# A mixture-of-experts layer on one core: experts visited alternately by size, the last weight piece split at another place, and a fourth raw buffer

## The chip, the cores and the metric

The kernel runs on one core of a Trainium2 chip. The metric is the device time of one execution in microseconds (us). TensorE does the matmuls, VectorE and ScalarE the elementwise work, GpSimd the gathers and scatters by index, and SyncE issues most of the transfers between HBM and the on-chip memory (SBUF). Each engine works through its own program in order and meets the others at semaphores.

## The reference, cut to what matters

One decoder layer for 2048 tokens of width 1024: a state-space mixer, then a mixture of experts, then a final RMSNorm. The change touches the mixture of experts only:

```python
gates = (g_gate * e_gate).reshape(-1)                 # two experts per token, of 32
expert_id = (g_idx * EXPERTS_PER_GROUP + e_local).reshape(-1)
counts = jnp.bincount(expert_id, length=N_EXPERTS)
padded = ((counts + ROW_BLOCK - 1) // ROW_BLOCK) * ROW_BLOCK    # ROW_BLOCK = 128
...
def expert_block(args):
    xb, e = args                                      # 128 rows of tokens, one expert
    return (jax.nn.silu(xb @ w1[e]) * (xb @ w3[e])) @ w2[e]
...
out = jnp.zeros((n, d), f32).at[row_token].add(yr * row_gate[:, None])
```

Each expert has w1 and w3 of 1024 x 512 and w2 of 512 x 1024 in float32, 6 MB together. The order in which the experts are visited is free: each block's rows go back to their own tokens.

## The kernel before, in words

There are three parts, with a barrier between them: `build_mixer` (the mixer and, at its end, the routing), `build_experts`, and `build_combine` (the weighted sum and the last norm). The change touches the end of the first and the second.

**Routing** runs on VectorE as one chain, in which each operation waits for the one before (`link`). TensorE adds up the counts over all tokens (L1106 to L1108). VectorE then makes the number of 128-row blocks of each expert (`rt_nb`, L837 to L839), its running sum (L841), the slot of each token (L844 to L854), and one-hot rows (L858 to L862), with which TensorE builds the table of rows (L1113, 64 matmuls). While that runs, VectorE makes four words for each block (L866 to L874): its expert, whether an expert ends there, whether two experts later the first pieces are due (`freed`), and whether a multi-block expert ends there (`multi`). TensorE brings them into `blk` (L1119, L878), from which every engine loads them into registers.

**Experts.** Expert 0 comes first, then 1, up to 31. Every expert has at least one block. With these inputs the 32 experts have, in their order, 1 1 1 2 2 2 1 1 1 1 1 2 2 2 2 3 2 2 2 1 1 2 2 and then nine times 1 blocks: 46 blocks, of which 19 are experts of one block, 12 of two, one of three. A block's time on TensorE is one `step`: TensorE multiplies 128 gathered rows by pieces 0 to 3 (w1 and w3, two chunks each), and in the same step, between pieces 2 and 3, multiplies the hidden rows of the block before by pieces 4 and 5 (w2) of that block's expert.

The weights of an expert come in six pieces of 1 MB. A piece goes through three stages:

- SyncE loads it into one of three raw buffers in turn (`load_piece`, two transfers of 512 KB, L1173 and L1177). Piece n waits until piece n - 3 has been split.
- ScalarE rounds it to the high half (`high`, L1325), VectorE subtracts to get the low half (`low`, L1418). Both go into one of 8 slots of a ring.
- TensorE multiplies three times for each product (high by high, high by low, low by high).

Piece n takes the ring slot of piece n - 8, so it can be split only when that one has been used. This fixes the places of the splits in the step, which is written out by hand, and its order is the order in which ScalarE and VectorE work. In step g, with expert e for block g:

- if block g - 1 ended an expert of one block (`single`): pieces 2, 3, 4 and 5 of e are split in this step, where `first` of the same step needs 2 and 3;
- if block g - 1 ended any expert (`new`): piece 5 of e is split late in the step, after the second half of the rows;
- if block g - 1 ended an expert (`freed`): pieces 0 and 1 of the next expert, at the end of the step;
- if block g ends an expert of several blocks (`multi`): pieces 2, 3 and 4 of the next expert.

At the start of each step ScalarE, VectorE and TensorE load such words from `blk` into registers (L1252). `rows_high` (L1331) and `hidden_high` (L1336) are ScalarE's share of the rows and hidden rows, `silu` (L1341) closes its step; `rows_low`, `hidden_low` (both L1418) and `hidden` (L1438) are VectorE's.

Of the kernel before, what the change touches and what calls it, by code (L numbers as in the profile page):

```python
# [5 lines left out]
F32 = mybir.dt.float32  # L6
F32R = mybir.dt.float32r
I32 = mybir.dt.int32
# [42 lines left out]
def build_mixer(nc, x, ln_mix, ln_ffn, w_in, lam_re, lam_im, log_dt, b_re, b_im, c_re, c_im,  # L51
# [6 lines left out]
    with ctx:  # L58
# [87 lines left out]
        rt_tot, rt_nb, rt_one, rt_be, rt_bs = rv(NE), rv(NE), rv(NE), rv(NE), rv(NE)  # L146
# [6 lines left out]
        rt_mu = rv(NE)  # L153
        rt_b1 = rv(1)
# [12 lines left out]
        free = R4[:, 1000:1000 + NBT]  # L167

# [71 lines left out]
        s_rk = sem("ranks_ready")  # L240
        s_tri = sem("routing_constants")
# [11 lines left out]
        def _(sp):  # L253
# [112 lines left out]
            for j in range(NPC):  # L366
                if j >= RAW:
                    sp.wait_ge(region.s_pL, j + 1 - RAW)
                region.load_piece(sp, weights, 0, j)

        @block.gpsimd
        def _(pool):
# [29 lines left out]
            for i in range(NT):  # L402
                if i == TAU:
# [12 lines left out]
                    nc.gpsimd.iota(zi, pattern=[[P, NBT]], base=2 * S + 1, channel_multiplier=1).then_inc(s_tri, 1)  # L416
                stat(i, ssq2, rstd2, s_sq2, s_rs2)

            for j in range(EARLY):
                pool.wait_ge(region.s_pH, j + 1)  # L420
                at = slice(2 * PC * j, 2 * PC * j + PC)
                nc.gpsimd.tensor_tensor(out=region.wL[:, at], in0=region.raw[j % RAW], in1=region.wH[:, at].bitcast(F32),
                                        op=ALU.subtract).then_inc(region.s_pL, 1)

        @block.scalar
        def _(act):
# [143 lines left out]
            for j in range(EARLY):  # L570
                act.wait_ge(region.s_raw[j % RAW], 32 * (j // RAW + 1))
                nc.scalar.activation(region.wH[:, 2 * PC * j:2 * PC * j + PC], region.raw[j % RAW],
# [3 lines left out]
        def _(dve):  # L576
# [206 lines left out]
            dve.wait_ge(s_tri, 6)  # L783
# [6 lines left out]
            link(nc.vector.tensor_copy(pf, pi))  # L790
            link(ts(rt_b1, pf, 1.0, None, ALU.add))
# [73 lines left out]
            be = rt_be  # L865
            link(ts(rt_bk, be, pf, None, ALU.is_le))  # L866
            link(red(rt_eb[:, 0:1], rt_bk, AX.X, ALU.add))
            link(ts(rt_eb[:, 0:1], rt_eb[:, 0:1], float(NE - 1), None, ALU.min))
            link(ts(rt_bk, be, rt_b1, None, ALU.is_equal))
            link(red(rt_eb[:, 1:2], rt_bk[:, 0:NE - 1], AX.X, ALU.add))  # L870
            link(red(rt_eb[:, 2:3], rt_bk[:, 0:NE - 2], AX.X, ALU.add))
            link(ts(rt_mu, rt_nb, 1.5, None, ALU.is_ge))
            link(tt(out=rt_bk, in0=rt_bk, in1=rt_mu, op=ALU.mult))
            link(red(rt_eb[:, 3:4], rt_bk[:, 0:NE - 1], AX.X, ALU.add))  # L874
# [10 lines left out]
        def _(pe):  # L885
# [218 lines left out]
            pe.wait_ge(s_tri, 6)  # L1104
# [3 lines left out]
            nc.tensor.matmul(AX2[1][:, 0:NE], ones, rt_tot, start=True, stop=True).then_inc(s_rk, 1)  # L1108
            for i in range(NT):
# [22 lines left out]
RAW, RING, NPC, PC = 3, 8, 6, 2048  # L1132
EARLY = 4
HP = 6


class Region:
# [3 lines left out]
    def __init__(self, nc, ctx):  # L1141
# [6 lines left out]
        assert AT["R7"][1] - AT["R7"][0] == RAW * PC  # L1148
        self.raw = [self.own(f"raw{j}", AT["R7"][0] + PC * j, PC, F32) for j in range(RAW)]
# [3 lines left out]
        self.s_raw = [sem(f"piece_loaded{j}") for j in range(RAW)]  # L1153
# [11 lines left out]
    def load_piece(self, sp, weights, e, j):  # L1165
# [3 lines left out]
        dst = self.raw[j % RAW].rearrange("p (k n) -> p k n", k=2)  # L1169
# [576 lines left out]
```

## Time and profile before

| | us |
|---|---|
| median of 3 runs | 2131.74 (2130.0 to 2137.38) |
| the profiled execution | 2143.81 |
| its span | 2141.8 |
| mixer and start of the routing (TensorE busy 891.19) | 0 to 1023 |
| routing chain, to the barrier | 1023 to 1095 |
| start of the experts, to the first `silu` | 1095 to 1122 |
| the 45 steps from the first to the last `silu` | 1122 to 2034.4 |
| last block's second product | 2034.4 to 2046 |
| combine | 2046 to 2141.8 |

The `silu` of ScalarE (L1341) stands once in each block, right behind the last matmul of that block's first product, so the distance between two of them is the time of a step. A row's start is in us from the start of the span. What stands in brackets is the time in which the engine was idle ahead of the instruction, and what ended it.

### The profile page before, as it was taken

The numbers are of one execution on the slowest core, as the hardware profiler recorded it, in microseconds if no ns is written. First come the engines' busy times: TensorE is split into PE (matmuls) and PEld (weight loads), VectorE is DVE, ScalarE is ACT, GpSimd is POOL, SyncE is SP. The second block draws the span as 40 slices with busy tenths as digits, with TensorE's granted clock in tenths as the row PEclk, the third lists the DMA queues.
The fourth block names the chain that finished last, engine by engine and source line by source line (L and its number), as shares of the span: only waits on it lengthen the run. The fifth ranks groups of instructions, "written<-read, shape, count | busy, mean of one in ns | idle before, by whom it ended". The sixth has DMA issues, their size and how long they took to land. (4 is left out here: it accounts for less than half of the span.)

```text
span 2141.8 us, 30225 instructions
## 1 busy us (share of the span) xinstructions
PE 1774.9 (83%) x7610; PEld 1216.8 (57%) x7611; DVE 1117.9 (52%) x1660; ACT 716.8 (33%) x804; POOL 311.0 (15%) x405
## 2 busy tenths in 40 slices
PE   6985994879999789999167999889999989988810
PEld 3444542744554555454156787778888877766610
DVE  5923777155566101111746666765545565667638
ACT  3331320221111111111225445645434454565512
POOL 2100000000000000000311131122222221211115
PEclk9998997989999899999569999999999999999955
DMA  7127202441111411110337677986656777798887
GB/s 236 35 92 148 95 13 118 138 167 60 47 42 60 147 59 50 59 59 20 137 138 271 240 262 262 320 290 231 239 176 214 256 254 245 260 317 301 279 324 322
DMA packets 152373, 373.97 MB, mean 175 GB/s; under 512 B 20864, under 2 KB 29136, under 8 KB 151280
## 3 DMA queue, kind: packets, MB, share of 16 engines
q1 hardware_dynamic: 136000, 314.38, 43.0%
q0 software_dynamic: 13872, 49.97, 6.3%
q10 hardware_dynamic: 2448, 8.91, 1.0%
q8 instruction: 33, 0.54, 0.1%
q14 instruction: 20, 0.16, 0.0%
HBM read 308.99 MB, written 64.23 MB: 174 GB/s over the span
## 5 line engine op out<-in xcount | busy, mean ns | idle before, releaser
L1418 DVE TENSOR_TENSOR split<-raw,split 128x2048 f32 (+1 forms) x188 | 430.2, 2289 | 155.2 <-ACT split L1325 137.2
L1053 PE MATMUL UP<-arena 128*128 128x512 f32 x1024 | 449.6, 597 | 9.5 <-issue 8.4
L1325 ACT ACTIVATE split<-raw 128x2048 f32 (+1 forms) x188 | 359.8, 1915 | 195.8 <-DMA raw<-in_moe_w 96.7
L1526 PE MATMUL H<-split,xH 128*128 x736 | 304.4, 414 | 65.4 <-DVE split L1418 63.6
L1053 PEld LDWEIGHTS UP<-arena 128*128 128x128 f32 x1024 | 193.8, 192 | 242.4 <-issue 241.0
L1528 PE MATMUL H<-split,xL 128*128 x736 | 295.7, 402 | 0.0
L1527 PE MATMUL H<-split,xH 128*128 x736 | 294.6, 400 | 0.0
L904 PE MATMUL UP<-arena 128*128 128x512 f32 x512 | 223.9, 596 | 0.0
L1526 PEld LDWEIGHTS H<-split,xH 128*128 128x128 f32 x736 | 142.4, 194 | 102.6 <-issue 75.7
L754 DVE SCALAR_TENSOR_TENSOR arena<-arena,UP 128x512 f32<-128x512 f32 x32 | 22.0, 687 | 329.8 <-ACT arena L524 328.2
L904 PEld LDWEIGHTS UP<-arena 128*128 128x128 f32 x512 | 96.8, 191 | 116.4 <-issue 115.9
L1526 PE MATMUL YB<-split,hH 128*128 (+1 forms) x368 | 150.4, 409 | 13.4 <-DVE hL L1418 12.7
L1528 PEld LDWEIGHTS H<-split,xL 128*128 128x128 f32 x736 | 142.5, 194 | 31.1
L1527 PEld LDWEIGHTS H<-split,xH 128*128 128x128 f32 x736 | 142.8, 194 | 27.6
L1527 PE MATMUL YB<-split,hH 128*128 (+1 forms) x368 | 145.3, 395 | 0.0
L1528 PE MATMUL YB<-split,hL 128*128 (+1 forms) x368 | 145.2, 394 | 0.0
L392 POOL TENSOR_SCALAR stats<-stats 128x1 f32<-128x1 f32 x32 | 9.1, 286 | 918.6 <-ACT arena L529 641.9
L1418 DVE TENSOR_TENSOR xL<-XB,xH 128x512 fp32r<-128x512 f32 x94 | 64.6, 687 | 140.9 <-ACT xH L1331 128.7
L1331 ACT ACTIVATE xH<-XB 128x512 fp32r<-128x512 f32 x94 | 55.8, 593 | 181.7 <-PE XB L1522 113.4
L734 DVE TENSOR_TENSOR M<-A,arena 128x128 f32<-128x128 f32 x256 | 99.6, 389 | 17.0 <-DVE arena L739 8.6
L1279 POOL COPY idx<-token 128x1 int32 (+1 forms) x48 | 36.6, 763 | 454.1 <-PE XB L1522 414.9
L739 DVE TENSOR_TENSOR arena<-arena 128x64 f32 x256 | 70.0, 274 | 37.2 <-DVE arena L737 1.3
(234 smaller groups left out, 1902.5 us busy)
## 6 DMA issues: line engine op xcount, KB each, us to landing
raw<-in_moe_w SPq DMA_DIRECT2D x384, 512.0 KB, 4.7
arena<-in_x SPq DMA_DIRECT2D x32, 512.0 KB, 4.3
arena<-y_d SPq DMA_DIRECT2D x32, 512.0 KB, 18.4
arena<-W_d SPq DMA_DIRECT2D x16, 512.0 KB, 3.3
arena<-in_ssm_w_out SPq DMA_DIRECT2D x2, 4096.0 KB, 13.4
arena<-T_d SPq DMA_DIRECT2D x16, 512.0 KB, 3.6
arena<-G_d SPq DMA_DIRECT2D x32, 256.0 KB, 4.1
h_d<-arena SPq DMA_DIRECT2D x16, 512.0 KB, 2.9
```

The costliest lines, as they stand in the source:

```text
L734: tt(out=M4[:, :, :, :], in0=A4[:, :, :, :], in1=old.unsqueeze(1).broadcast_to([P, 2, 2, PR]), op=ALU.mult).then_inc(s_sc, 1)
L739: tt(out=new, in0=new, in1=T2, op=ALU.add).then_inc(s_sc, 1)
L754: nc.vector.scalar_tensor_tensor(out=sg[:, f], in0=sg[:, f], scalar=1.0, in1=UP[nh][:, 0:BK], op0=ALU.add, op1=ALU.mult).then_inc(s_g1, 1)
L904: last = nc.tensor.matmul(UP[i % 2][:, BK * nh:BK * nh + BK], hT[i % 2][:, P * k:P * k + P], w_in_sb[:, k, BK * nh:BK * nh + BK], start=(k ...
L1053: last = nc.tensor.matmul(UP[nh][:, BK * vg:BK * vg + BK], hT[i % 2][:, P * k:P * k + P], w[:, D * vg + BK * nh:D * vg + BK * nh + BK], st ...
L1279: nc.gpsimd.tensor_copy(idx[j][:, :], token[:, bass.ds(x, 1)]).then_inc(s_idx, 1)
L1325: nc.scalar.activation(out, raw[j % RAW][:, :], ACT.Copy).then_inc(s_pH, 1)
L1331: nc.scalar.activation(xH[j][:, BK * half:BK * half + BK], XB[:, :], ACT.Copy).then_inc(s_xH, 1)
L1418: sub = lambda out, a, h: nc.vector.tensor_tensor(out=out, in0=a, in1=h.bitcast(F32), op=ALU.subtract)
L1526: nc.tensor.matmul(out, aH, wH[:, at], start=start, stop=False)
L1527: nc.tensor.matmul(out, aH, wL[:, at], start=False, stop=False)
L1528: return nc.tensor.matmul(out, aL, wH[:, at], start=False, stop=stop)
```

## The change

Three things are edited together.

1. **Order of the experts.** VectorE makes a key of 32 x blocks + (31 - expert) for each expert (expert 0 gets 4096 more and stays first), ranks the keys, and puts rank r at the position where a fixed pattern has r: 0, 16, 8, 24, 4, 20, 12, 28, 2, 18, 10, 26, 6, 22, 14, 30, 1, 17 and so on. Two small matmuls on TensorE broadcast the result. With these inputs the block counts in the order of the visit become 1 1 2 1 2 1 2 1 2 1 2 1 2 1 1 1 3 1 2 1 2 1 2 1 2 1 2 1 2 1 1 1. SyncE loads the number of the next expert into a register ahead of its six pieces. The four words of each block are now made ahead of the one-hot rows, since the expert's place must be known first.
2. **Piece 5.** If block g - 1 ended an expert of several blocks, piece 5 of e is split at the start of step g, ahead of the rows; after an expert of one block it stays where it was.
3. **Four raw buffers** in one tensor (the fourth lies over the upper half of R6), with a semaphore for each of the six pieces; the address of a buffer is worked out in a register. Piece n waits until piece n - 4 has been split. Piece 3 of the first expert waits for the last router matmul instead of a split.

```diff
             for j in range(NPC):
+                if j == RAW - 1:
+                    sp.wait_ge(s_hn, NT)
+                    sp.wait_ge(s_lg, NT)
                 if j >= RAW:
                     sp.wait_ge(region.s_pL, j + 1 - RAW)
-                region.load_piece(sp, weights, 0, j)
+                region.load_piece(sp, weights, 0, j, 0)
...
             link(ts(rt_nb, rt_ci, 1.0, None, ALU.max))
+            link(stt(out=rt_key, in0=rt_nb, scalar=float(NE), in1=rt_kb, op0=ALU.mult, op1=ALU.add))
+            link(tt(out=rt_kd, in0=rt_kn, in1=ident[:, 0:NE].unsqueeze(1).broadcast_to([P, 2, NE]), op=ALU.mult))
+            link(red(rt_kc, rt_kd, AX.X, ALU.add))
+            link(ts(rt_gt, rt_key, rt_kc[:, 1:2], None, ALU.is_gt))
+            link(red(rt_rk, rt_gt, AX.X, ALU.add))
+            link(ts(rt_pos, rt_R, rt_rk, None, ALU.is_equal))
+            link(ts(rt_po[:, 0, :], rt_pos, rt_kc[:, 0:1], None, ALU.mult))
+            link(ts(rt_po[:, 1, :], rt_pos, pf, None, ALU.mult))
+            dve.sem_inc(s_or, 1)
             link(nc.vector.memset(rt_one, 1.0))
-            link(nc.vector.tensor_tensor_scan(rt_be, rt_one, rt_nb, 0.0, ALU.mult, ALU.add))
-            link(tt(out=rt_bs, in0=rt_be, in1=rt_nb, op=ALU.subtract))
-
+            dve.wait_ge(s_on, 1)
+
+            link(nc.vector.tensor_copy(rt_on.rearrange("p v e -> p (v e)"), AX2[1][:, P:P + 2 * NE]))
+            link(nc.vector.tensor_tensor_scan(rt_be, rt_one, rt_nbo, 0.0, ALU.mult, ALU.add))
+            link(tt(out=rt_bs, in0=rt_be, in1=rt_nbo, op=ALU.subtract))
+            link(tt(out=rt_gt, in0=rt_pos, in1=rt_bs, op=ALU.mult))
+            link(red(rt_rk, rt_gt, AX.X, ALU.add))
+            link(ts(rt_dg, ident[:, 0:NE], rt_rk, None, ALU.mult))
+            dve.sem_inc(s_or, 1)
...
+            link(nc.vector.tensor_copy(blk[:, WORDS * NBT + 1:WORDS * NBT + 1 + NE], rt_ord[0:1, :]))
+            dve.wait_ge(s_on, 2)
+
+            link(nc.vector.tensor_copy(rt_bs, AX2[1][:, 2 * P:2 * P + NE]))
...
+            pe.wait_ge(s_or, 1)
+            nc.tensor.matmul(AX2[1][:, P:P + 2 * NE], ones[0:NE, :], rt_po[0:NE].rearrange("p v e -> p (v e)"),
+                             start=True, stop=True).then_inc(s_on, 1)
+            pe.wait_ge(s_or, 2)
+            nc.tensor.matmul(AX2[1][:, 2 * P:2 * P + NE], ones[0:NE, :], rt_dg[0:NE, :], start=True, stop=True).then_inc(s_on, 1)
...
-RAW, RING, NPC, PC = 3, 8, 6, 2048
+RAW, RING, NPC, PC = 4, 8, 6, 2048
 EARLY = 4
+RAW_AT = AT["R7"][1] - RAW * PC
...
+    def raw_piece(self, n):
+
+        at = ((n + 1) % RAW) * PC
+        return self.raw[:, at:at + PC] if isinstance(at, int) else self.raw[:, bass.ds(at, PC)]
+
+    def load_piece(self, sp, weights, e, j, place):
 
         w1, w3, w2 = weights
         row = bass.ds(e, 1)
-        dst = self.raw[j % RAW].rearrange("p (k n) -> p k n", k=2)
+        dst = self.raw_piece(NPC * place + j).rearrange("p (k n) -> p k n", k=2)
...
             with sp.Fori(0, NE - 1) as i:
+                e = word(sp, i + (WORDS * NBT + 2), NE - 1)
                 for j in range(NPC):
                     sp.wait_ge(s_pL, NPC * i + (NPC + j + 1 - RAW))
-                    region.load_piece(sp, weights, i + 1, j)
+                    region.load_piece(sp, weights, e, j, i + 1)
...
-                act.wait_ge(s_raw[j % RAW], 32 * (2 * e + j // RAW + 1))
+                act.wait_ge(s_raw[j], 32 * e + 32)
                 slot = 2 * ((NPC * e + j) % RING)
                 out = wH[:, bass.ds(slot * PC, PC)] if not isinstance(slot, int) else wH[:, slot * PC:slot * PC + PC]
-                nc.scalar.activation(out, raw[j % RAW][:, :], ACT.Copy).then_inc(s_pH, 1)
+                nc.scalar.activation(out, region.raw_piece(NPC * e + j), ACT.Copy).then_inc(s_pH, 1)
...
-                    single = new - word(act, 3 * NBT + g - 1, 1)
+                    ended = word(act, 3 * NBT + g - 1, 1)
+                    single = new - ended
                     freed = word(act, 2 * NBT + g - 1, 1)
                     with act.If(single > 0):
                         high(e, 2)
+                        act.nop()
+                    with act.If(ended > 0):
+                        high(e, 5)
                         act.nop()
                 rows_high(g + 1, 1 - j, 0, not peeled)
...
-                    with act.If(new > 0):
+                    with act.If(single > 0):
                         high(e, 5)
                         act.nop()
```

ScalarE in a step of the experts (second half of the loop's body), from the wait of the split of piece 2 to the high half of the first half of the rows (xH). `raw_51` is a raw buffer. Before:

```order
L1325 ISA [waits piece_loaded2]
L1325 REGISTER_ALU
L1325 ACTIVATE split<-raw_51 128x2048
L1363 UNCONDITIONAL_BRANCH
L1328 ISA
L1331 ACTIVATE xH_6365<-XB 128x512 [waits first_product,rows_transposed]
```

The same place now:

```order
L1375 ISA [waits piece_loaded2]
L1375 ISA
L1375 ACTIVATE split<-raw 128x2048
L1414 UNCONDITIONAL_BRANCH
L1417 COMPARE_AND_BRANCH
L1372 ISA
L1375 ISA [waits piece_loaded5]
L1375 ISA
L1375 ACTIVATE split<-raw 128x2048
L1417 UNCONDITIONAL_BRANCH
L1378 ISA
L1381 ACTIVATE xH_6410<-XB 128x512 [waits first_product,rows_transposed]
```

A second branch with a split of piece 5 now stands between the split of piece 2 and the rows; VectorE has the same pair of branches ahead of its `rows_low`.

VectorE in the routing, from the block counts to the slots of the tokens. Before:

```order
L839 TENSOR_SCALAR arena<-arena 128x32 [waits dve_chain]
L840 MEMSET arena 128x32 [waits dve_chain]
L841 SCALAR_TENSOR_TENSOR arena<-arena 128x32 [waits dve_chain]
L842 TENSOR_TENSOR arena<-arena 128x32 [waits dve_chain]
L844 SCALAR_TENSOR_TENSOR arena<-arena,AX 128x512 [waits dve_chain]
```

Now, from the same place to the running sum (L871):

```order
L857 TENSOR_SCALAR arena<-arena 128x32 [waits dve_chain]
L858 SCALAR_TENSOR_TENSOR arena<-arena 128x32 [waits dve_chain]
L859 TENSOR_TENSOR arena<-arena,ident 128x64 [waits dve_chain]
L860 TENSOR_REDUCE arena<-arena 128x2 [waits dve_chain]
L861 TENSOR_SCALAR arena<-arena 128x32 [waits dve_chain]
L862 TENSOR_REDUCE arena<-arena 128x1 [waits dve_chain]
L863 TENSOR_SCALAR arena<-arena 128x32 [waits dve_chain]
L864 TENSOR_SCALAR arena<-arena 128x32 [waits dve_chain]
L865 TENSOR_SCALAR arena<-arena 128x32 [waits dve_chain]
L867 MEMSET arena 128x32 [waits dve_chain]
L870 COPY arena<-AX 128x64 [waits expert_order_ready,dve_chain]
L871 SCALAR_TENSOR_TENSOR arena<-arena 128x32 [waits dve_chain]
```

Between the counts (L839, now L857) and the slots (L844, now L892) stood 3 operations; now there stand 26: the same three, 14 new ones, and the 9 of the words (L879 to L887), which stood behind the one-hot rows before. Three more new operations stand at the start of the chain.

## Rows read from the trace of the kernel before

**Rows 1.** Window of the 45 steps: us, busy (instructions) of each engine, PEclk, DMA share, GB/s

```profile
1122.00:2034.40 912.40, 835.48 (x3780) 677.08 (x3778) 560.13 (x409) 472.20 (x410) 202.48 (x267) 0.98 0.74 260
```

**Rows 2.** Windows: five steps after one-block experts; 17 steps in multi-block experts

```profile
1304.00:1418.30 114.30, 97.56 (x422) 78.26 (x421) 83.27 (x55) 69.86 (x56) 21.52 (x30) 0.94 0.92 321
1418.30:1727.00 308.70, 303.94 (x1429) 250.12 (x1428) 164.45 (x133) 139.31 (x133) 78.69 (x102) 1.00 0.63 221
```

**Rows 3.** Timeline of ScalarE: ten of the 46 silu instructions

```profile
1121.94 0.60 ACT L1341 ACTIVATE sil<-H 128x512 f32<-128x512 f32 x1 [0.85 <-PE H L1528]
...
1193.21 0.58 ACT L1341 ACTIVATE sil<-H 128x512 f32<-128x512 f32 x1
...
1267.74 0.60 ACT L1341 ACTIVATE sil<-H 128x512 f32<-128x512 f32 x1 [0.18 <-PE H L1528]
...
1286.22 0.60 ACT L1341 ACTIVATE sil<-H 128x512 f32<-128x512 f32 x1 [1.99 <-PE H L1528]
...
1304.00 0.60 ACT L1341 ACTIVATE sil<-H 128x512 f32<-128x512 f32 x1 [0.17 <-PE H L1528]
...
1418.26 0.60 ACT L1341 ACTIVATE sil<-H 128x512 f32<-128x512 f32 x1
...
1727.04 0.60 ACT L1341 ACTIVATE sil<-H 128x512 f32<-128x512 f32 x1 [0.18 <-PE H L1528]
...
1774.90 0.58 ACT L1341 ACTIVATE sil<-H 128x512 f32<-128x512 f32 x1
...
1849.37 0.60 ACT L1341 ACTIVATE sil<-H 128x512 f32<-128x512 f32 x1 [0.18 <-PE H L1528]
...
2034.38 0.60 ACT L1341 ACTIVATE sil<-H 128x512 f32<-128x512 f32 x1 [1.98 <-PE H L1528]
```

**Rows 4.** Timeline of TensorE: matmuls that began behind a wait

```profile
1312.70 0.49 PE L1526 MATMUL H<-split,xH 128*128 x1 [2.38 <-DVE split L1418]
...
1428.42 0.49 PE L1526 MATMUL YB<-split,hH 128*128 x1 [0.64 <-DVE hL L1418]
...
1735.75 0.49 PE L1526 MATMUL H<-split,xH 128*128 x1 [2.38 <-DVE split L1418]
...
1749.88 0.49 PE L1526 MATMUL H<-split,xH 128*128 x1 [2.15 <-DVE split L1418]
...
1858.08 0.49 PE L1526 MATMUL H<-split,xH 128*128 x1 [2.38 <-DVE split L1418]
...
1871.11 0.49 PE L1526 MATMUL H<-split,xH 128*128 x1 [1.05 <-DVE split L1418]
```

**Rows 5.** Windows behind two of these waits (PEclk is the number before DMA share)

```profile
1312.00:1320.00 8.00, 7.29 (x27) 5.92 (x28) 6.80 (x6) 4.79 (x5) 1.40 (x3) 0.79 0.87 301
1858.00:1866.00 8.00, 7.85 (x35) 6.40 (x36) 6.08 (x5) 4.48 (x4) 3.01 (x3) 1.00 0.89 308
```

**Rows 6.** Timeline of ScalarE: splits in the steps from 1286.22 and from 1849.37

```profile
1296.29 1.91 ACT L1325 ACTIVATE split<-raw 128x2048 f32 x1
...
1853.36 1.92 ACT L1325 ACTIVATE split<-raw 128x2048 f32 x1 [3.39 <-issue]
...
1863.78 1.92 ACT L1325 ACTIVATE split<-raw 128x2048 f32 x1 [1.60 <-DMA raw<-in_moe_w]
```

**Rows 7.** Page, part 5: the subtraction that makes low halves (VectorE)

```profile
L1418 DVE TENSOR_TENSOR split<-raw,split 128x2048 f32 (+1 forms) x188 | 430.2, 2289 | 155.2 <-ACT split L1325 137.2
```

**Rows 8.** Page, part 6: the weight transfers

```profile
raw<-in_moe_w SPq DMA_DIRECT2D x384, 512.0 KB, 4.7
```

**Rows 9.** Timeline, routing: TensorE's answer to VectorE, and the words

```profile
1065.04 0.31 PE L1108 MATMUL AX<-arena 128*128 128x32 f32 x2
...
1065.38 0.19 DVE L837 TENSOR_SCALAR arena<-AX 128x32 int32<-128x32 f32 x1 [4.03 <-PE AX L1108]
...
1080.84 0.23 DVE L866 TENSOR_SCALAR arena<-arena 128x32 f32<-128x32 f32 x1
...
1082.67 0.19 DVE L874 TENSOR_REDUCE arena<-arena 128x1 f32<-128x31 f32 x1
```

More of the change, by code:

```diff
@@ L153, in build_mixer @@
         rt_mu = rv(NE)
+        rt_kn, rt_kd, rt_on, rt_po = rv(2, NE), rv(2, NE), rv(2, NE), rv(2, NE)
+        rt_kb, rt_gt, rt_pos, rt_dg, rt_R = rv(NE), rv(NE), rv(NE), rv(NE), rv(NE)
+        rt_kc = rv(2)
+        rt_rk = rv(1)
+        rt_nb, rt_key, rt_nbo, rt_ord = rt_kn[:, 0, :], rt_kn[:, 1, :], rt_on[:, 0, :], rt_on[:, 1, :]
         rt_b1 = rv(1)
@@ L240, in build_mixer @@
         s_rk = sem("ranks_ready")
+        s_or = sem("expert_keys_sorted")
+        s_on = sem("expert_order_ready")
         s_tri = sem("routing_constants")
@@ L416, in _ @@
                     nc.gpsimd.iota(zi, pattern=[[P, NBT]], base=2 * S + 1, channel_multiplier=1).then_inc(s_tri, 1)
+                    for b in range(4):
+                        nc.gpsimd.iota(spread[:, EG * b:EG * b + EG], pattern=[[4, 2], [8, 2], [16, 2]],
+                                       base=b // 2 + 2 * (b % 2), channel_multiplier=0).then_inc(s_tri, 1)
                 stat(i, ssq2, rstd2, s_sq2, s_rs2)
@@ L421, in _ @@
                 at = slice(2 * PC * j, 2 * PC * j + PC)
-                nc.gpsimd.tensor_tensor(out=region.wL[:, at], in0=region.raw[j % RAW], in1=region.wH[:, at].bitcast(F32),
+                nc.gpsimd.tensor_tensor(out=region.wL[:, at], in0=region.raw_piece(j), in1=region.wH[:, at].bitcast(F32),
                                         op=ALU.subtract).then_inc(region.s_pL, 1)
@@ L790, in _ @@
             link(nc.vector.tensor_copy(pf, pi))
+            link(nc.vector.tensor_copy(rt_R, spread))
+            link(ts(rt_kb, iof[:, 0:NE], -1.0, float(NE - 1), ALU.mult, ALU.add))
+            link(ts(rt_kb[:, 0:1], rt_kb[:, 0:1], 4096.0, None, ALU.add))
             link(ts(rt_b1, pf, 1.0, None, ALU.add))
@@ new lines, in _ @@
+            link(nc.vector.tensor_tensor_scan(rt_be, rt_one, rt_nbo, 0.0, ALU.mult, ALU.add))
[4 more added lines that the diff above has]
+            dve.sem_inc(s_or, 1)
+            be = rt_be
+            link(ts(rt_bk, be, pf, None, ALU.is_le))
+            link(red(rt_eb[:, 0:1], rt_bk, AX.X, ALU.add))
@@ new lines, in _ @@
+            link(ts(rt_eb[:, 0:1], rt_eb[:, 0:1], float(NE - 1), None, ALU.min))
+            link(ts(rt_bk, be, rt_b1, None, ALU.is_equal))
+            link(red(rt_eb[:, 1:2], rt_bk[:, 0:NE - 1], AX.X, ALU.add))
+            link(red(rt_eb[:, 2:3], rt_bk[:, 0:NE - 2], AX.X, ALU.add))
+            link(ts(rt_mu, rt_nbo, 1.5, None, ALU.is_ge))
+            link(tt(out=rt_bk, in0=rt_bk, in1=rt_mu, op=ALU.mult))
+            link(red(rt_eb[:, 3:4], rt_bk[:, 0:NE - 1], AX.X, ALU.add))
+            link(nc.vector.tensor_copy(blk[:, WORDS * NBT + 1:WORDS * NBT + 1 + NE], rt_ord[0:1, :]))
@@ L863, in _ @@
                    op=ALU.is_equal).then_inc(s_oh, 1)
[L865 to L874, printed above, removed]
             dve.sem_inc(s_rt, 1)
@@ L1103, in _ @@
             pe.wait_ge(s_rt, 4)
-            pe.wait_ge(s_tri, 6)
+            pe.wait_ge(s_tri, 10)
             pe.wait_ge(s_lc, NT)
@@ L1145, in __init__ @@
         self.nc, self.base = nc, base
-        assert AT["R7"][1] - AT["R7"][0] == RAW * PC
-        self.raw = [self.own(f"raw{j}", AT["R7"][0] + PC * j, PC, F32) for j in range(RAW)]
+        assert AT["R7"][1] - AT["R7"][0] == (RAW - 1) * PC
+        self.raw = self.own("raw", RAW_AT, RAW * PC, F32)
         split = self.own("split", 0, 2 * RING * PC, F32R)
@@ L1152, in __init__ @@
         sem = lambda name: ctx.enter_context(nc.semaphore(name))
-        self.s_raw = [sem(f"piece_loaded{j}") for j in range(RAW)]
+        self.s_raw = [sem(f"piece_loaded{j}") for j in range(NPC)]
         self.s_pH = sem("pieces_high")
@@ L1458, in step @@
                     new = word(dve, NBT + g - 1, 1)
-                    single = new - word(dve, 3 * NBT + g - 1, 1)
+                    ended = word(dve, 3 * NBT + g - 1, 1)
+                    single = new - ended
                     freed = word(dve, 2 * NBT + g - 1, 1)
@@ L1462, in step @@
                         low(e, 2)
+                        dve.nop()
+                    with dve.If(ended > 0):
+                        low(e, 5)
                         dve.nop()
@@ L1480, in step @@
                 if not peeled:
-                    with dve.If(new > 0):
+                    with dve.If(single > 0):
                         low(e, 5)
```

22 lines of the change are left out of this document (11 added, 11 removed).

## The prediction

> **What bounds the kernel now.** I read first the window of the steps: from the first to the last `silu` the experts take 912.4 of 2141.8 us, with TensorE busy for 835.5 us and the DMA engines for 0.74 of the time [rows 1]. On the mean neither is full, so the next view splits this stage. In the five steps from 1304 DMA is busy for 0.92 and moves 321 GB/s, while TensorE has 16.7 us without work; in the 17 steps from 1418.3 TensorE is busy for 303.9 of 308.7 us and DMA for 0.63 [rows 2]. The five are steps that follow a one-block expert, the 17 belong to experts of several blocks. So the bound changes with the size of the expert.
>
> The `silu` marks give each kind of step its price [rows 3]:
>
> - A step that follows a one-block expert (I call it S). There are 18, in four runs: 1193.21 - 1121.94 = 71.27 (3 steps), 1418.26 - 1304.00 = 114.26 (5), 1774.90 - 1727.04 = 47.86 (2), 2034.38 - 1849.37 = 185.01 (8). Sum 418.4, mean 23.2 us.
> - The first step that follows an expert of several blocks (M): 1304.00 - 1286.22 = 17.78 us. There are 13.
> - A further block of the same expert (B): 1286.22 - 1267.74 = 18.48 us. There are 14.
>
> The new order has the same numbers of S, M and B, since each step is named by the expert before it and only the last expert has nothing behind it. The order by itself removes no step; it can only change what one costs. That is why I price S, M and B one by one, not the experts.
>
> **What S consists of.** The waits of TensorE show two things. In S it waits 2.38 us for the split of piece 2, each time, to 1735.75 and to 1858.08, and this is not a late transfer: ScalarE starts that split 3.99 us behind its `silu` mark (1853.36 against 1849.37) after 3.39 us marked "issue", in which it loads the step's words; the split takes it 1.92 us and VectorE 2.29 us [rows 3, 4, 6, 7]. The change leaves the words and this chain where they are, so the 2.38 us stay. The second part is transfers: TensorE waits 2.15 us to 1749.88 and 1.05 us to 1871.11 for piece 0 of the next expert, behind splits that ScalarE begins late (piece 5 waited 1.60 us for its transfer) [rows 4, 6]. Up to that second wait the two steps took 1749.88 - 2.15 - 1727.04 = 20.69 and 1871.11 - 1.05 - 1849.37 = 20.69 us. With the 0.18 us by which a punctual `silu` begins behind TensorE, an S whose transfers are on time costs 20.9 us.
>
> **The change, part by part.**
>
> *Transfers.* With three buffers the load of piece n starts when piece n - 3 has been split, lands 4.7 us later in the median [rows 8], and ScalarE is already there. With four it starts one split earlier, about 3 us. After an expert of several blocks, piece 5 was split 10.1 us behind the mark (1296.29 against 1286.22 [rows 3, 6]); now it can start at 4.0, and the load that it releases starts 6 us earlier. Alternation puts an M in front of 13 of the 18 S; in the old order only three stand behind an M. So those 13 begin with pieces 2 and 3 in the buffers. Their late part vanishes: 20.9 us. I add 0.1 us for the second branch and the address in a register (no row shows it; from nothing to 0.3, I take the low side, since loading five words takes only 3.39 us). I add 0.3 us for TensorE's clock: behind the wait to 1312.70 the granted clock is 0.79 over 8 us (the lower level of 1.2 GHz for about 3.4 of them, so 1.7 us lost); behind the equal wait to 1858.08 it stays at 1.00 [rows 4, 5]. The trace has five such waits of 2.38 us, of which three are shown, and one was followed by a drop, so 1.7/5. **S costs 21.3 us in 13 places.**
>
> The other five are two at the start, two in the middle and the last one. The first four stand in runs, and in those a step needs 6 pieces of 1.05 MB and 1 MB of rows, 7.3 MB; at 321 to 340 GB/s that is 21.6 to 22.9 us, from which the extra buffer takes a part once: 22.0 each. The last keeps its 20.4. Sum: 13 x 21.3 + 4 x 22.0 + 20.4 = 385.3 us, **33.1 us less** than 418.4.
>
> *M gets dearer.* ScalarE and VectorE work in order. Piece 5 now stands ahead of the rows and of the hidden rows in M, as the pieces of the next expert already stand ahead of the hidden rows in B. What that costs B is the wait of TensorE for the low half of the hidden rows: 0.64 us to 1428.42 [rows 4]. In M the split starts about 4.0 us behind the mark and leaves VectorE at about 8.6; rows and hidden rows follow to about 9.9, and TensorE wants them at 9.3. So I take 0.64 + 0.1 for the branch: 13 x 0.75 = **9.8 us more**. The bounds are nothing (the hidden rows pass in the gap) and 1.5 us a step.
>
> By the Trainium skill, "TensorE: Matmul & The Clock Gate", section "Architectural detail: the array is 16× 32×32, not 1× 128×128", ScalarE and VectorE take their queue strictly first in, first out; by that rule the split delays all behind it, as in my sum, and if an engine could pass it the 9.8 us would be nothing. The trace agrees, with VectorE's hidden rows behind its split.
>
> *B stays.* Its chain is unchanged; behind an S its VectorE starts some tenths later. 14 x 0, bounds -3 and +7 us.
>
> *Routing.* The chain of VectorE has no cover: the other engines wait for the tables. Each of its small operations costs (1082.67 - 1080.84)/8 = 0.23 us [rows 9]. Three new ones at the start, 14 between counts and slots, and the 9 of the words, which lay under TensorE's 64 matmuls before and lie on the path now: 26 x 0.23 = 5.9. One trip to TensorE and back is exposed (the second is covered by the words): 0.34 us from the matmul's start to VectorE [rows 9], and as much for the way there, 0.7. **6.6 us more.** Bounds 5 and 9.
>
> *Nothing else.* SyncE's load of the expert's number lies ahead of a wait for a split. The start of the experts waits for the gathers and the first splits, not for the fourth buffer. The third part, combine, is untouched.
>
> **The sum.** -33.1 + 9.8 + 6.6 = -16.7 us. The profiled execution took 2143.8 us and would take 2127.1; it lies 12 us above the median of 2131.7, so the median becomes **2115**.
>
> **The rivals.**
>
> *More is gained.* M hides its split, and the runs of S cost 21.3 too: 9.8 + 2.8 us more, and with no drop of the clock 3.9 more: 2098. For it speaks that ScalarE and VectorE are only half busy in this stage (472 and 560 of 912 us [rows 1]); against it the 0.64 us that B pays. Chance 0.17.
>
> *The clock eats it.* TensorE now meets a pause in each S and each M. If each of the 13 S with its 2.38 us is followed by 3.4 us at 1.2 GHz, as behind 1312.70 [rows 5], they cost 22.7 instead of 21.3: 18 us, and the time is 2133, no change. Against it: four of five such pauses had no drop. Chance 0.15. The Trainium skill says in the same page, section "HAM oscillation — how this bites in real kernels", that gaps in the matmuls which recur can send the clock to half each time; that is this rival.
>
> *The transfers stay late.* The change then doesn't do what it says: S keeps 23.2, and M and routing still cost 16.4: 2148, slower. For it: 0.92 of DMA in the five steps. Against: in a trio of S, B and M the load is 2 experts and 3 blocks, 15.7 MB in about 59 us, 266 GB/s, and 321 have been moved [rows 2]. Chance 0.08.
>
> *Slower by one wait.* Piece 5 of M is asked for 6 us sooner than before. If it is not yet in its buffer, ScalarE stands in front of the rows, and TensorE behind them. Each us costs 13; from 1.3 us a step the gain is gone, and at 2.5 us more the time is 2147. Against it: piece 5's load now starts at the split of piece 1, a whole step or more before M. Chance 0.07.
>
> **How the numbers follow.** My forecast, with its neighbours from 2104 to 2126, has 0.53. A measurement tells about 0.3% from no change, 6.4 us. Faster: 0.53, less 0.03 at its upper edge, the 0.17, and a part of the clock's case: 0.70. Within 0.3%: 0.16. Slower: 0.14. The range leaves out part of the best case and the two slow ones: 2096 to 2134.
>
> **What would show it.** In the new trace: S marks 21 to 21.6 us apart with the wait of 2.4 us for piece 2 in each, and hardly any wait of ScalarE for weights behind an M; M at 18.5 with a wait of TensorE for the hidden rows; B at 18.5 to 18.8; the routing 6 to 7 us longer before the first gather; 46 `silu` within about 890 us. I am wrong if S stays above 22.5 (transfers or clock), or if M goes beyond 19.3.

## The result, and the profile after

The changed kernel takes 2148.35 us (median of 4 runs, 2145.81 to 2150.82), the kernel before 2130.94 beside it: the ratio is 1.0075, with a 95% interval of 1.005 to 1.01. I had forecast 2115, between 2096 and 2134, and gave "slower" 0.14. The change costs 17.4 us where I expected a gain of 16.7. A few executions, two of the kernel before and one of a variant (raw4_old), took 7% longer or about twice as long, and the ratios leave them out.

I set the trace of the new kernel against two of the kernel before, the one shown ahead of the prediction and a second execution (called before_again). First the window of the 45 steps, with the same columns as in [rows 1]; after:

```profile
1117.60:2038.60 921.00, 838.97 (x3780) 676.46 (x3778) 557.48 (x409) 467.82 (x409) 220.22 (x267) 0.97 0.72 256
```

and before_again:

```profile
1116.70:2015.80 899.10, 829.84 (x3780) 672.65 (x3778) 559.64 (x409) 472.27 (x409) 216.26 (x267) 0.98 0.74 263
```

The steps grew by 8.6 us against [rows 1] and by 21.9 against the second execution, with the same instructions on TensorE and VectorE. The marks of `silu` (a mark is the start of one) give this by kind of step (means, sums in brackets):

| | S (18) | M (13) | B (14) | 45 steps |
|---|---|---|---|---|
| before, as in [rows 1, 3] | 23.24 (418.4) | 17.77 (231.0) | 18.79 (263.0) | 912.4 |
| before_again | 22.72 (408.9) | 17.77 (231.1) | 18.51 (259.1) | 899.1 |
| forecast | 21.4 (385.3) | 18.5 (240.8) | 18.79 (263.0) | 889.1 |
| after | 21.92 (394.6) | 20.14 (261.9) | 18.90 (264.6) | 921.0 |

S became cheaper, but M became dearer by 2.36 us, three times the forecast. ScalarE's timeline of the new kernel shows one M (1303.40 to 1323.30) and one S (to 1345.74); compare [rows 3, 6]:

```profile
1303.40 0.60 ACT L1391 ACTIVATE sil<-H 128x512 f32<-128x512 f32 x1 [1.99 <-PE H L1586]
1308.59 1.92 ACT L1375 ACTIVATE split<-raw  x1 [4.60 <-issue]
1310.41 0.58 ACT L1381 ACTIVATE xH<-XB 128x512 fp32r<-128x512 f32 x1
...
1323.30 0.60 ACT L1391 ACTIVATE sil<-H 128x512 f32<-128x512 f32 x1 [0.19 <-PE H L1586]
1327.55 1.92 ACT L1375 ACTIVATE split<-raw  x1 [3.66 <-issue]
...
1345.74 0.60 ACT L1391 ACTIVATE sil<-H 128x512 f32<-128x512 f32 x1 [0.19 <-PE H L1586]
```

In M the split of piece 5 starts 5.19 us behind the mark (5.18 in the mean of 13), in S the split of piece 2 starts 4.25 behind it. VectorE follows in that M with the low half of the weights, then of the rows (xL), then of the hidden rows (hL):

```profile
1311.00 2.29 DVE L1472 TENSOR_TENSOR split<-raw,split  x1 [6.28 <-ACT split L1375]
1313.21 0.68 DVE L1472 TENSOR_TENSOR xL<-XB,xH 128x512 fp32r<-128x512 f32 x1
1313.81 0.68 DVE L1472 TENSOR_TENSOR hL<-HB,hH 128x512 fp32r<-128x512 f32 x1
```

and TensorE, whose matmul ahead of the first row ended at 1312.51, waits there, then again in the S:

```profile
1313.95 0.66 PE L1580 MATMUL XB<-ident,xg 128*128 128x128 f32 x4 [1.44 <-DVE xL L1472]
1314.81 0.49 PE L1584 MATMUL YB<-split,hH 128*128 x1 [0.20 <-issue]
...
1332.45 0.49 PE L1584 MATMUL H<-split,xH 128*128 x1 [2.73 <-DVE split L1472]
```

So the wait in M is not for the hidden rows, as I had it. TensorE's transposes of the next rows go into XB, and XB is free only when VectorE has made xL from it. The table of TensorE's waits over the steps (in total, times, longest); after:

```profile
PE H L1584 <- DVE split L1472: 47.9, 18, 3.1
PE XB L1580 <- DVE xL L1472: 18.6, 13, 2.0
PE YB L1584 <- DVE hL L1472: 12.4, 13, 1.3
PE YB L1584 <- issue: 2.8, 13, 0.2
```

before_again:

```profile
PE H L1526 <- DVE split L1418: 57.6, 34, 4.0
PE YB L1526 <- DVE hL L1418: 9.7, 14, 2.5
PE HB L1554 <- DVE hm L1438: 0.6, 1, 0.6
PE XB L1522 <- DVE xL L1418: 0.2, 1, 0.2
```

Two things are to be seen. The waits for a split fell from 34 to 18, one per S: the second wait of S, for the late pieces, is gone, and only the one for piece 2 is left. And a new wait stands in each M, 18.6 us in all. The page has the same from ScalarE's side; before_again, then after:

```profile
L1325 ACT ACTIVATE split<-raw 128x2048 f32 (+1 forms) x188 | 359.8, 1915 | 195.3 <-DMA raw<-in_moe_w 96.3
```

```profile
L1375 ACT ACTIVATE split<-raw (+1 forms) x188 | 359.4, 1913 | 239.9 <-issue 124.3
...
raw<-in_moe_w SPq DMA_DIRECT2D x384, 512.0 KB, 4.5
```

ScalarE no longer waits for a weight transfer in the steps (96.3 us, 75 times, in before_again). A load of 512 KB still lands in 4.5 us, so the transfers are not faster but earlier. What is left of the price of S is seen in the windows of two of its steps (PEclk is the number before DMA share), and the third row is one of the two longest M:

```profile
1384.56:1405.49 20.93, 18.35 (x85) 14.87 (x85) 16.58 (x12) 13.81 (x12) 6.43 (x6) 1.00 0.89 316
1323.30:1345.74 22.44, 19.71 (x85) 15.94 (x85) 16.66 (x12) 13.81 (x11) 4.85 (x6) 0.92 0.85 301
1485.47:1507.14 21.67, 19.88 (x85) 15.68 (x84) 7.63 (x7) 8.40 (x8) 1.44 (x4) 0.92 0.36 132
```

The first S keeps the granted clock at 1.00 and takes 20.93 us; in the second the clock falls to its lower level (1.2 GHz) for a while and it takes 22.44 with the same work. 12 of the 18 S and 2 of the 13 M look like the latter. The kernel before had such falls too, in 11 of the 18 S of its first profile and in none of its M. Two of these S, in a row:

```profile
1304.00:1326.03 22.03, 19.65 (x85) 15.87 (x84) 16.56 (x11) 13.96 (x11) 4.88 (x6) 0.92 0.95 329
1326.03:1349.18 23.15, 20.61 (x89) 16.52 (x89) 16.75 (x12) 14.04 (x12) 6.54 (x8) 0.93 0.93 326
```

The routing chain, from the cast of the expert numbers to the first instruction behind the barrier; before_again, then after:

```profile
1021.19 0.23 DVE L787 CAST arena<-arena 128x128 f32<-128x128 int32 x1 [7.04 <-ACT arena L544]
...
1088.95 0.20 DVE L1445 TENSOR_SCALAR token<-rows 128x68 int32<-128x68 int32 x1 [0.54 <-PEq L58]
```

```profile
1016.25 0.23 DVE L802 CAST arena<-arena 128x128 f32<-128x128 int32 x1 [7.03 <-ACT arena L559]
...
1090.98 0.20 DVE L1499 TENSOR_SCALAR token<-rows 128x68 int32<-128x68 int32 x1 [0.54 <-PEq L58]
```

It takes 74.73 us against 67.76: 7.0 more. The whole difference of the spans of these two executions, 2144.6 - 2123.4 = 21.2 us, is then: S -14.3, M +30.8, B +5.5, routing +7.0, from there to the first `silu` -1.1, the end behind the last `silu` -1.6, and the mixer, which the change does not touch, -4.9 (its end is the start of the cast).

### The profile page after: what moved, and what is told of

The parts are those of the page before. It is cut to its first block and busy times, and to the rows that moved or that the text cites. A ratio compares the mean times of both kernels' runs of the same rounds, so it can differ in the third digit from the quotient of the medians.

```text
span 2144.6 us, 31030 instructions
## 1 busy us (share of the span) xinstructions
PE 1772.8 (83%) x7614; PEld 1213.4 (57%) x7615; DVE 1119.5 (52%) x1677; ACT 712.2 (33%) x804; POOL 329.5 (15%) x409
## 5 line engine op out<-in xcount | busy, mean ns | idle before, releaser
L1472 DVE TENSOR_TENSOR split<-raw,split (+1 forms) x188 | 430.2, 2289 | 255.0 <-ACT split L1375 245.1
L1375 ACT ACTIVATE split<-raw (+1 forms) x188 | 359.4, 1913 | 239.9 <-issue 124.3
L1341 POOL COPY odx<-rows 128x1 int32 x46 | 70.1, 1523 | 286.1 <-DVE yo L1497 286.1
L1329 POOL COPY idx<-token 128x1 int32 (+1 forms) x48 | 22.0, 458 | 459.6 <-PE XB L1580 413.8
```

Of the source, the lines that this page charges most:

```text
L1329: nc.gpsimd.tensor_copy(idx[j][:, :], token[:, bass.ds(x, 1)]).then_inc(s_idx, 1)
L1341: nc.gpsimd.tensor_copy(odx[j][:, :], rows[:, bass.ds(y, 1)]).then_inc(s_odx, 1)
L1375: nc.scalar.activation(out, region.raw_piece(NPC * e + j), ACT.Copy).then_inc(s_pH, 1)
L1472: sub = lambda out, a, h: nc.vector.tensor_tensor(out=out, in0=a, in1=h.bitcast(F32), op=ALU.subtract)
```

## The experiments

Each was timed beside the kernel before on its own chip. "M" and "S" are means from the marks of its profile. before_again is the kernel before unchanged, in one profiled execution:

> The kernel before, profiled once more. The first profile of it lasted 2143.8 us where its other runs took 2131, and its mixer, which no edit touches, ended 11 us later than that of the changed kernel. If that is chance of one execution, this profile ends the mixer near 1016 us and lasts about 2131; if it belongs to the program, the mixer ends at 1027 again.

It took 2125.35 us, 18.5 less than the first profile, 13.3 of it in the steps, all in S and B. So the baseline of S from one execution is uncertain by 0.5 us a step; M is 17.77 in both.

**Which part costs?** Three kernels, against the changed one.

order_only keeps the sorted order and its routing, and has three raw buffers and the old place of piece 5:

```diff
-RAW, RING, NPC, PC = 4, 8, 6, 2048
+RAW, RING, NPC, PC = 3, 8, 6, 2048
...
-                    with act.If(ended > 0):
-                        high(e, 5)
-                        act.nop()
...
-                    with act.If(single > 0):
+                    with act.If(new > 0):
                         high(e, 5)
```

> Only the order of the experts is changed; three buffers and the late split of piece 5 as before. Theory A (the early piece 5 is what made the steps M dear, the order itself helps the transfers): M back at 17.8, S at 22 instead of 23.2, routing 7 us longer, so 2131 + 7 - 18 x 1.2 = 2116 to 2126. Rival B (alternation itself costs, since each S has its pause and then the lower clock): S stays above 23, so 2136 to 2145.

late5 undoes only the last two hunks, on both engines, and keeps order and four buffers.

> The changed kernel with the split of piece 5 at its old place in every step; new order and four buffers stay. Theory A: the 13 steps M fall from 20.0 to 17.8 us, S keeps 21.9, so 2148 - 28 = 2120, at most 2126. Rival B: piece 5 late makes the transfers late again, S goes back to 23.2 and eats 23 of the 28 us: 2140 to 2145.

same_order keeps the four buffers and the early piece 5, and visits the experts in the old order with the same routing instructions:

```diff
-                        nc.gpsimd.iota(spread[:, EG * b:EG * b + EG], pattern=[[4, 2], [8, 2], [16, 2]],
-                                       base=b // 2 + 2 * (b % 2), channel_multiplier=0).then_inc(s_tri, 1)
+                        nc.gpsimd.iota(spread[:, EG * b:EG * b + EG], pattern=[[1, EG]],
+                                       base=EG * b, channel_multiplier=0).then_inc(s_tri, 1)
...
-            link(stt(out=rt_key, in0=rt_nb, scalar=float(NE), in1=rt_kb, op0=ALU.mult, op1=ALU.add))
+            link(stt(out=rt_key, in0=rt_nb, scalar=0.0, in1=rt_kb, op0=ALU.mult, op1=ALU.add))
```

> The changed kernel, but the rank and position tables are filled so that the experts keep their old order; the routing chain has the same length, and piece 5 and the four buffers are as changed. Theory A (M is dear wherever it stands; the four buffers shorten S in the runs of one-block experts only a little): 2131 + 7 + 28 - 10 = about 2156 (2148 to 2160). Rival B (the order is what costs): 2138 or less.

| | us | ratio (95%) | S | M | B | steps |
|---|---|---|---|---|---|---|
| order_only | 2118.55 | 0.9955 (0.9939 to 0.9972) | 22.17 | 17.81 | 18.45 | 888.9 |
| late5 | 2118.06 | 0.9959 (0.9944 to 0.9974) | 21.85 | 17.81 | 18.74 | 887.2 |
| same_order | 2150.02 | 1.0101 (1.0071 to 1.013) | 22.05 | 20.20 | 18.86 | 923.5 |

late5 answers it: with piece 5 back behind the rows M is 17.81 again. The steps take 33.8 us less than in the changed kernel, 30.4 of them in M, and the ratios to before differ by 1.16%, 25 us. One M of late5:

```profile
1238.82 0.60 ACT L1391 ACTIVATE sil<-H 128x512 f32<-128x512 f32 x1 [1.99 <-PE H L1580]
...
1256.63 0.60 ACT L1391 ACTIVATE sil<-H 128x512 f32<-128x512 f32 x1 [0.19 <-PE H L1580]
```

same_order pays M in the old order just as well, so the price belongs to the place of the split, not to the order.

**Does the place matter only ahead of the rows?** mid5 is the changed kernel with the early branch moved behind both the rows' first half and the hidden rows:

```diff
-                    with act.If(ended > 0):
-                        high(e, 5)
-                        act.nop()
                 rows_high(g + 1, 1 - j, 0, not peeled)
...
                     hidden_high(g - 1)
+                    with act.If(ended > 0):
+                        high(e, 5)
+                        act.nop()
```

> The changed kernel with piece 5 in the steps M neither at the start nor at its old place, but behind the first half of the rows and the hidden rows. Theory F (M costs more because ScalarE and VectorE pass the split ahead of the rows, so its place is all): M near 17.8, at most 18.3, time 2118 to 2125. Rival G (a third split chain in M costs wherever it stands before the second product): M at 19 or more, 2133 and above.

It took 2111.36 us (0.9919, 0.9891 to 0.9947), M 17.81, and piece 5 is split 6.87 us behind the mark instead of 10.09. So the early split is free once it stands behind the first half of the rows and the hidden rows. The 7 us less than late5 lie in the steps (883.8) and around them; the two ran on different chips, and I claim no gain from them.

**The early split alone.** p5_only is the kernel before with nothing but the edit of piece 5 (three buffers at fixed addresses, old order):

```diff
-                    single = new - word(act, 3 * NBT + g - 1, 1)
+                    ended = word(act, 3 * NBT + g - 1, 1)
+                    single = new - ended
...
+                    with act.If(ended > 0):
+                        high(e, 5)
+                        act.nop()
```

> The kernel before with only piece 5 of the steps M moved to their start; fixed buffer addresses, old order, three buffers. Theory H (the wait comes from the skipped branch ahead and the place in the queue): M near 20, so 2129 + 13 x 2.2 = 2157, less what S gains by earlier transfers in its three places behind an M. Rival I (the address worked out in a register is what delays the split): M at 18.5, as my sum had it: 2138.

It took 2153.55 us (1.0127, 1.009 to 1.0164), M 19.46: this edit alone costs 1.3%. Its split in M:

```profile
1281.62 0.60 ACT L1341 ACTIVATE sil<-H 128x512 f32<-128x512 f32 x1 [1.99 <-PE H L1536]
1286.59 1.92 ACT L1325 ACTIVATE split<-raw 128x2048 f32 x1 [4.37 <-issue]
1288.41 0.58 ACT L1331 ACTIVATE xH<-XB 128x512 fp32r<-128x512 f32 x1
```

It starts 4.92 us behind the mark in the mean, so the address worked out in a register is not what makes M dear: with it the split starts at 5.11 in same_order, which has the order of p5_only, and at 5.18 in the changed kernel, 0.19 and 0.26 us later.

p5_first is the changed kernel with the two branches at the start of a step exchanged, on both engines:

```diff
-                    with act.If(single > 0):
-                        high(e, 2)
-                        act.nop()
                     with act.If(ended > 0):
                         high(e, 5)
                         act.nop()
+                    with act.If(single > 0):
+                        high(e, 2)
+                        act.nop()
```

> The changed kernel with the two branches at the start of a step exchanged: piece 5 (steps M) ahead of piece 2 (steps S). If the skipped branch is a part of M's price (in M the split of piece 5 began 5.2 us behind the mark, in S that of piece 2 4.2), M falls from 20.1 to 19.2 and S rises by 0.5 to 1 us: 2148 - 12 + 13 = about 2149 (2143 to 2156). If a skipped branch costs nothing and M is dear by the place alone, M stays at 20.1 and S at 21.9: 2148, with both prices unmoved.

It took 2150.77 us (1.0087, 1.0054 to 1.0121). The split in M starts at 4.84, 0.34 earlier, and M falls to 19.55 (about 0.25 of the 0.59 us because the clock fell in none of its M); that in S starts 0.16 later and S rises to 22.34. What the one gains the other loses, 7.7 against 7.5 us in the profiles.

**The fourth buffer alone.** raw4_old is the kernel before with four buffers in one tensor, a semaphore per piece and the wait at the first load:

```diff
-RAW, RING, NPC, PC = 3, 8, 6, 2048
+RAW, RING, NPC, PC = 4, 8, 6, 2048
...
-                nc.scalar.activation(out, raw[j % RAW][:, :], ACT.Copy).then_inc(s_pH, 1)
+                nc.scalar.activation(out, region.raw_piece(NPC * e + j), ACT.Copy).then_inc(s_pH, 1)
```

> The kernel before with nothing but the four buffers and their semaphores: old order, late piece 5, no sorting in the routing. Theory C (a step behind a one-block expert has a floor of 20.9 to 22.4 us that does not come from transfers, and either the order or the fourth buffer alone reaches it): S at 22.0, M 17.8, B 18.7, and no 7 us of sorting, so 2112 to 2119 where the kernel before is at 2129. Rival D (the fourth buffer alone does not help in a run of one-block experts, since DMA is full there): S stays at 22.7, no change, 2126 to 2132.

It took 2113.14 us (0.9925, 0.9898 to 0.9953), S 21.58, M 17.77, no wait of ScalarE for a weight in the steps. The buffer alone does for S what order and buffer do together (late5 21.85), and pays no 7 us of routing. The small differences of S between the kernels with four buffers are no more than the falls of the clock in one profile each: TensorE waits 2.66 to 2.68 us in the S of all of them, and the clock fell in 7 of 18 in raw4_old and mid5 (21.58 and 21.66), 9 in late5, 12 in the changed kernel and 13 in same_order (22.05).

**What is left in S.** The split of piece 2 starts about 4 us behind the mark because five words are loaded ahead of it. words_late is late5 with two of them (`multi`, `freed`) loaded behind the first half of the rows, on both engines:

```diff
                 e = word(act, g, NE - 1)
-                multi = word(act, 3 * NBT + g, 1)
...
-                    freed = word(act, 2 * NBT + g - 1, 1)
...
                 rows_high(g + 1, 1 - j, 0, not peeled)
+                multi = word(act, 3 * NBT + g, 1)
+                if not peeled:
+                    freed = word(act, 2 * NBT + g - 1, 1)
```

> The kernel late5 (new order, four buffers, piece 5 at its old place), in which ScalarE and VectorE load only three of the five words of a step ahead of the first split, and the other two behind the first half of the rows. Theory C names those loads as the cause of the 2.4 to 2.8 us that TensorE waits for piece 2 in each S: two loads less are 1.4 us sooner, so S loses 1.3 us and most of its falls to the lower clock (0.9 us a step in the mean): 18 x 2 = 36 us off 2118, 2082 to 2100. Rival E (the wait is for the transfer or for VectorE's work of the step before): S stays at 21.9, 2118.

It took 2090.28 us (0.982, 0.9795 to 0.9845), S 20.22, M 17.81, B 18.99. One S:

```profile
1309.99 0.60 ACT L1391 ACTIVATE sil<-H 128x512 f32<-128x512 f32 x1 [0.19 <-PE H L1582]
1313.04 1.92 ACT L1375 ACTIVATE split<-raw  x1 [2.45 <-issue]
...
1330.01 0.60 ACT L1391 ACTIVATE sil<-H 128x512 f32<-128x512 f32 x1 [0.19 <-PE H L1582]
```

and the window of its steps:

```profile
1118.20:1979.50 861.30, 814.58 (x3780) 661.87 (x3778) 559.29 (x409) 469.27 (x410) 236.68 (x267) 1.00 0.75 274
```

The split starts 3.05 us behind the mark, TensorE's wait falls to 1.4 us, and the clock never falls in the steps.

words_more is the opposite, late5 with two more loads ahead of the split, whose values nobody uses:

```diff
                     freed = word(act, 2 * NBT + g - 1, 1)
+                    word(act, NBT + g - 1, 1)
+                    word(act, 2 * NBT + g - 1, 1)
```

> The kernel late5 with two more loads of words on ScalarE and VectorE at the start of each step, seven instead of five (their values are not used). Theory C: a load is 0.6 to 0.7 us, so the split of piece 2 starts at 5.6 us behind the mark instead of 4.2, TensorE waits 4.0 us for it instead of 2.66, each S is followed by the lower clock, 23.9 us; M and B wait too, as their rows start later (18.6 and 20.0): 2118 + 37 + 10 + 18 = 2183, range 2160 to 2195. Rival E (what VectorE has left from the step before sets the wait): S stays at 21.9 and the time at 2118.

It took 2198.93 us (1.0313, 1.0276 to 1.035), S 24.45, B 21.21, M 17.80:

```profile
1124.30:2092.80 968.50, 859.94 (x3781) 697.14 (x3779) 559.10 (x409) 466.33 (x409) 199.84 (x267) 0.94 0.67 244
```

The direction is as expected, the size just beyond the expected range of 2160 to 2195: S and B paid more than I had put (23.9 and 20.0; the clock fell in all 18 S and in 8 of the 14 B), and M paid nothing. The dose in the three kernels (3, 5, 7 words ahead of the split): the split starts at 2.97, 4.19, 5.26 us, TensorE waits 1.4, 2.7, 4.3 us in each S, and S takes 20.22, 21.85, 24.45 us.

**Which part do the late words need?** raw4_words is raw4_old with the same move of the words, order_words is order_only with it.

> The kernel before with the four buffers and the late loads of two words, old order, late piece 5. Theory J (without the pause for piece 2 the runs of one-block experts meet the rate of the DMA engines: 7.3 MB a step at about 345 GB/s is 21.3 us): S in the runs at 21.0 and only those behind an M at 20.2, so S 20.9 in the mean; M 17.8, B 19.0; no sorting, so 2090 + 12 - 7 = about 2095, slower than words_late. Rival K (order is worth nothing here either): S 20.2 as with the new order, 2083.

> New order and late words with three buffers at fixed addresses, late piece 5. Theory J: alternation alone keeps the weights on time behind an M, and a split has no address to work out, so S 20.3 to 20.8: 2088 to 2100. Rival L (with shorter steps the third buffer is missed, as the transfers of pieces 2 to 5 start one split later): S above 21.3, 2110 and more.

raw4_words took 2088.95 us (0.9799, 0.9774 to 0.9824), S 20.19, M 17.77: the lowest ratio of all, with the old order and the old routing, though its interval overlaps that of words_late. order_words took 2141.08 us (1.0047, 1.0023 to 1.0071), S 22.63, B 19.39, and ScalarE stands behind the transfers:

```profile
ACT split L1372 <- DMA raw<-in_moe_w: 135.9, 91, 3.9
```

With three buffers the earlier split only waits for its piece. The fourth buffer is needed for late words, the order is not. Why order_words is slower even than order_only, by 0.9%, is not settled: 13 of the 21 us that its steps take more lie in B, where the clock fell in 8 of 14 steps against 1, and its loads land in 5.0 us in the median against 4.5, but I have no run that separates the cause.

## Why the prediction was wrong

**The transfers: right.** ScalarE's waits for weights vanish behind M and everywhere else, and S has one wait, that for piece 2. An S in which the clock stays up takes 20.93 to 20.98 us (five of them; the very first S takes 21.46); I had 20.9. But two things beside it were off.

**The clock in S: missed.** I counted one drop in five pauses, 0.3 us an S. The clock fell in 12 of 18, at about 1.45 us each, which makes 21.92 of 20.95. I had looked only at the waits of 2.38 us and written that S waits so "each time". In the trace of before only five of the 18 S wait about that long for piece 2 (2.36 to 2.38), the others from 0.5 to 3.2 us, and the clock fell in 11 of the 18. That rate on 20.95 would have given 21.8, near the measured 21.92. It is in part my rival "The clock eats it", which had 0.15. The Trainium skill says in "TensorE: Matmul & The Clock Gate", section "HAM oscillation — how this bites in real kernels", that recurring gaps in the matmuls can send the clock to half each time. The traces agree in part: with a wait of about 2.7 us in each S the clock fell in 12 of 18 here and in 7 of 18 in mid5, with 1.4 us (words_late) in none. S cost 9.3 us more than forecast, 6.9 in the 13 behind an M and 2.4 in the other five.

**The gain of S: its base was one execution.** 418.4 us of [rows 1, 3] is 409 in another execution, so that the measured gain of S is 14.3 to 23.8 us, not 33.1. I corrected the total for the profiled execution being slow, by 12 us, but not the term.

**"M gets dearer": this is the step that failed.** 0.75 us forecast, 2.36 measured: 21 us of the error in 13 steps. I let the split of piece 5 start 4.0 us behind the mark, which is the row of an S [rows 6]. M starts later, and the trace of before had a row for it, ScalarE's first instruction in the M from 1286.22, which I did not use:

```profile
1291.09 0.60 ACT L1331 ACTIVATE xH<-XB 128x512 fp32r<-128x512 f32 x1 [4.27 <-issue]
```

That is 4.87 us behind the mark, 4.41 to 5.15 over the 13 M. With 5.2 instead of 4.0 the rest of my chain gives what came: VectorE starts its part 2.4 us later, leaves it at 9.8, finishes xL at 10.5, and TensorE wants XB at 9.1. The 2.36 us are 1.43 for XB, 0.21 behind it, about 0.25 for the two M in which the clock fell, and the rest, 0.47, TensorE's restart: the matmuls on either side of a pause no longer overlap (it is busy for 18.26 us in the M shown, where [rows 3] has 17.78 for the whole step). I had also named the wrong first consumer, the hidden rows at 9.3, where the transposes of the next rows ask first and hold up all behind them.

Why M's first instruction comes later than that of S is settled in part. The exchange of the branches takes 0.34 us away (p5_first) and fixed addresses 0.19 to 0.26 (p5_only against same_order and the changed kernel). By the Trainium skill, "Advanced Engine Details and Errata", section "Control Flow Timing", a compare-and-branch takes about 0.108 us; the exchange moved M by 0.34 and S by 0.16 us, so here the measurement is above it. Fetching of code does not explain it: the two instruction queues moved 6 packets over the 921 us, for 13 M. About 0.6 us between 4.2 and 4.84 stays open, with one hint that I did not test. Ahead of every M the `silu` at the mark ends a wait of 1.99 us, ahead of nearly every other step one of 0.2. The one B whose mark has the 1.99 us too starts its first ScalarE instruction at 4.57 us where the B at the same place of the loop's body start at 4.09 to 4.12; in late5 it is 4.38 against 3.91 to 3.94. So some 0.45 us may belong to how long ScalarE stood before the mark, and not to the step behind it.

**B: inside its bounds.** +1.6 us against the first execution and +5.5 against the second, with 0.95 us of waiting for the hidden rows in each of 13 where before_again had 0.69.

**Routing: right.** 6.6 forecast, 7.2 and 7.0 measured. It buys nothing, since the old order with four buffers does as well.

**The sum.** In the terms of the profiled execution I forecast 2127.1 and got 2146.4. The 19.3 us are S +9.3, M +21.1, B +1.6, routing +0.6, and against them the mixer -11.1, the start and the end of the experts -1.9; these add up to +19.6. The mixer, which the change leaves alone, ends 5 and 11 us earlier than in the two executions of before. That is open: over all profiles the kernels with the sorting in their routing end it at 1016.3 to 1024.8 and those without it at 1021.2 to 1027.3, so the ranges overlap and much of it can be chance of single executions.

**The other rivals.** "Slower by one wait" had the right victim, ScalarE in front of the rows in M, and the right time (2147), for another reason: piece 5 was always in its buffer, and ScalarE was late by itself. "The transfers stay late" gives the measured time too (2148), and is refuted by the waits: a time that fits is no evidence for its mechanism.

## What to carry to other kernels

When work is moved to the front of an engine's step, time the front from the same kind of step: read where that engine's first instruction stands behind the mark there, and count what each consumer behind it, the next transpose into a shared buffer included, has left. An edit that is free behind the short operations that TensorE waits for (mid5) can cost 1.3% ahead of them (p5_only). Test the parts of a joint change one by one: here one extra buffer gave -0.75%, the order gave -0.45% and nothing on top of it, and the third part took all of it back and more; and where the first instruction of a step is marked "issue", the register words ahead of it are the next thing to move (-1.3% more).

## What the runs showed of the hardware

Loading a word from SBUF into a register costs ScalarE about 0.6 us (from 3 to 5 words the split moved by 1.22 us, from 5 to 7 by 1.07), as much as a 128x512 `silu` (0.60); I had not priced it, since the change leaves the words where they are. And a wait of TensorE can cost more than its length, because the granted clock may fall behind it. In the S of words_late the waits for the split are 1.05 to 1.87 us and the clock fell behind none. In the five kernels with four buffers and about 2.7 us (2.5 to 3.1) it fell in 7 to 13 of 18 steps, and in words_more, with 3.8 to 4.8 us, in all 18; there it was 0.94 over the whole window. The length of one wait does not decide it alone: in the changed kernel an S with 3.09 us kept its clock and one with 2.49 did not, and of the M it fell in two with 1.56 us and not in those with 1.58 and 2.00.
